# Retention layer: per-sequence state updates as four 32-row products side by side, spread amid and around the gate tiles, with the low parts of the gate weights last and the sample outputs in two steps

## What was changed

- The update products of a sequence are no longer eight with 64 rows (all 64 sample tokens, keys masked to the sequence) but two sets of four with 32 rows: the four sequences of a half lie in 32 rows, and head h has rows 32h to 32h + 31 of `KK` (keys) and `VV` (values), which ScalarE spreads. Set c holds the four heads for half c of the state's rows; the loads, semaphores and stores of a state go by the same halves, and `keys_of` is one multiplication by a per-row factor into one of two buffers.
- `SETS` places each set ahead of a gate tile or halfway through it.
- In the first tile of a gate unit the products with the high parts of the weights come first and those with the low part last; the low part is made in two halves (`low_half`).
- The sample outputs of sequences 0 to 3 are normalised with head 2, those of 4 to 7 with head 3. PSUM banks are assigned anew, and in the last gate unit two transposes stand ahead of a tile rather than behind it.

```diff
@@ -46,8 +46,8 @@
 IN_ORDER = (6, 7, 0, 1, 2, 3, 4, 5)
 STREAM = ([("in", u) for u in IN_ORDER] + [("cache", s) for s in range(NSEQ)]
           + [("out", u) for u in range(2)] + [("moe0", n) for n in range(3 * NE)]
-          + [("rin", u) for u in range(8)] + [("state", 0), ("rin", 8), ("state", 1), ("rin", 9), ("state", 2)]
-          + [("rin", 10), ("state", 3), ("state", 4), ("rin", 11), ("state", 5), ("state", 6), ("state", 7), ("rout", 0)]
+          + [("rin", u) for u in range(8)] + [("state", 0), ("rin", 8), ("state", 1), ("rin", 9), ("state", 2), ("state", 3)]
+          + [("rin", 10), ("state", 4), ("state", 5), ("rin", 11), ("state", 6), ("state", 7), ("rout", 0)]
           + [("rout", u) for u in range(1, 4)]
           + [("moe1", n) for n in range(3 * NE)])
 
@@ -110,7 +110,9 @@
         s = u % 6 if kind in ("moe0", "moe1") else PLACE[kind, u]
         if kind in ("moe0", "moe1") and s < 2 and u // 6 % 2 or (kind, u) in (PARTED[0], PARTED[2]):
             continue
-        total[s] += {"cache": 64, "state": 32}.get(kind, 16)
+        if kind == "state":
+            continue
+        total[s] += {"cache": 64}.get(kind, 16)
         out[kind, u] = total[s]
     return out
 
@@ -133,7 +135,10 @@
 RANK = [TILES.index(t) for t in range(3)]
 
 
-STATES = [(0, 1), (2, 3, 4), (5, 6, 7)]
+SETS = {(0, 0): ((1, 0), (1, 1)), (0, 1): (None, (2, 0)), (0, 2): ((2, 1), None),
+        (1, 0): (None, (3, 0)), (1, 1): ((3, 1), (4, 0)), (1, 2): ((4, 1), (5, 0)),
+        (2, 0): (None, (5, 1)), (2, 1): ((6, 0), (6, 1)), (2, 2): ((7, 0), (7, 1))}
+NO_SETS = (None, None)
 TURNS_O = [(0, 0), (1, 0), (0, 1), (1, 1), (0, 2), (1, 2), (2, 0), (2, 1), (2, 2), (3, 0), (3, 2), (3, 1)]
 
 
@@ -247,37 +252,39 @@
             if 0 < n <= 4:
                 take(("rturn", n - 1, t), 4 + (3 * n + t) % 2)
 
-    def state(s, last=False):
-        for j in range(8):
-            take(("update", s, j), ((5, 0, 1, 2) if last else (3, 4, 5, 2))[j % 4])
-
-    def head(h):
-        take(("inner", h), 0)
-        take(("rstate", h, 0), 1)
-        take(("rstate", h, 1), 2)
-        take(("ro", h, 0), 3)
-        take(("ro", h, 1), 4)
+    def update(s, c):
+        for h in range(RH):
+            take(("update", s, 4 * c + h), 2 + h)
 
     take(("sinner",), 1)
     take(("so", 0), 6)
+    update(0, 0)
+    take(("inner", 0), 1)
+    take(("rstate", 0, 0), 0)
+    update(0, 1)
+    take(("rstate", 0, 1), 1)
+    take(("ro", 0, 0), 7)
+    take(("ro", 0, 1), 1)
     take(("so", 1), 7)
-    head(0)
     for n in range(4):
-        take(("rin", 8 + n, 0), 0)
+        for t in range(3):
+            ahead, amid = SETS.get((n, t), NO_SETS)
+            if ahead:
+                update(*ahead)
+            take(("rin", 8 + n, t), (0, 1, 0)[t])
+            if amid:
+                update(*amid)
         if n < 3:
-            state(STATES[n][0])
-        take(("rin", 8 + n, 1), 1)
-        take(("rin", 8 + n, 2), 2)
-        if n < 3:
-            state(STATES[n][1])
-            head(n + 1)
-            for i in STATES[n][2:]:
-                state(i, True)
+            take(("inner", n + 1), 1)
+            for c in range(2):
+                take(("rstate", n + 1, c), 2 + c)
+            for t in range(2):
+                take(("ro", n + 1, t), 4 + t)
     for i, (n, t) in enumerate(TURNS_O):
-        take(("oturn", n, t), (5, 3, 4)[i % 3] if i < 4 else (6, 7, 3)[i % 3])
+        take(("oturn", n, t), 2 + i % 2 if i < 4 else (6, 7, 3)[i % 3])
     for u in range(2):
         for t in range(3):
-            take(("proj", 1, t, u), 2 * t + u)
+            take(("proj", 1, t, u), 2 * t + u if t else 1 - u)
     turn("x3")
     moe(1)
     return use
@@ -337,8 +344,8 @@
     c["qdecay"] = np.tile(qd.reshape(1, -1), (128, 1))
     kd = 255 - i[:, None, None] - 128 * np.arange(2)[None, :, None]
     c["kdecay"] = (np.exp(kd * lg[None, None, :]) * ks).reshape(128, -1)
-    k8 = np.exp((DSEQ - 1 - i % DSEQ)[:, None, None] * lg[None, None, :]) * ks
-    c["ksel"] = np.where((i[:, None] % SAMPLE // DSEQ == np.arange(NSEQ)[None, :])[:, :, None], k8, 0).reshape(128, -1)
+    k8 = np.exp((DSEQ - 1 - i % DSEQ) * lg[i // 32]) * ks
+    c["kmask"] = np.where(i[:, None] % 32 // DSEQ == np.arange(4)[None, :], k8[:, None], 0)
     pack = lambda names: np.concatenate([np.asarray(c[n], f).reshape(128, names[n]) for n in names], 1)
     return pack(COMMON), pack(ATTN_C), pack(RET_C)
 
@@ -532,7 +539,9 @@
         rst = part(3 * 20).rearrange("p (t j) -> p t j", t=3)
         innS = part(RH * 64).rearrange("p (h i) -> p h i", h=RH)
         at_kd = at[0]
-        kd = part(D).rearrange("p (h d) -> p h d", h=RH)
+        KD = part(512).rearrange("p (b d) -> p b d", b=2)
+        KK = part(512).rearrange("p (g d) -> p g d", g=2)
+        VV = slot(3)[:, LOW_X:SLOT].rearrange("p (g n) -> p g n", g=2)
         st_out = part(1024).rearrange("p (b n) -> p b n", b=2)
         here = at[0]
         RE = part(1024).rearrange("p (b n) -> p b n", b=2)
@@ -662,13 +672,8 @@
                 return arena[32 * n - 32:32 * n + 32, 0:512]
             return v[64:128, 2, n, :]
 
-        def update_of(j):
-
-            h, c = 2 * (j // 4) + j % 2, j // 2 % 2
-            return h, c, slice(64 * (j % 2), 64 * (j % 2) + 64)
-
         def state_rows(states, s, half):
-            return states[s, 2 * half:2 * half + 2].rearrange("h (c p) n -> p (h c) n", p=128)
+            return states[s, :, 128 * half:128 * half + 128, :].rearrange("h p n -> p h n")
 
         def gated_places(n, t):
 
@@ -714,6 +719,14 @@
                     dve.tensor_tensor(single(w), w, rounded(key)[:, k], ALU.subtract).then_inc(rin_low, 1)
                 return
             dve.tensor_tensor(single(weights(key)), weights(key), rounded(key), ALU.subtract).then_inc(low_ready, 1)
+
+        def low_half(dve, d, half):
+            key, k = PARTED[d], slice(KC // 2 * half, KC // 2 * half + KC // 2)
+            dve.wait_ge(high_ready, whole_parts(d) + KC // 2)
+            w = weights(key)[:, k]
+            last = dve.tensor_tensor(single(w), w, rounded(key)[:, k], ALU.subtract)
+            if half:
+                last.then_inc(low_ready, 1)
 
         def expert_slot(j):
             return slot(j).rearrange("p (k n) -> p k n", k=KC if j < 4 else 4)
@@ -817,7 +830,7 @@
                         else:
                             wait_let_go(sp, BEFORE[kind, u])
                         sp.dma_start(weights((kind, u))[:, 4 * half:4 * half + 4, :],
-                                     state_rows(A["state_ret"][0], u, half)).then_inc(landed[where], 16)
+                                     state_rows(A["state_ret"][0], u, half)).then_inc(state_in[u % 2][half], 16)
                     continue
                 wait_let_go(sp, BEFORE[kind, u])
                 if kind == "cache":
@@ -884,24 +897,25 @@
             pool.dma_start(arena[:, 0:sum(RET_C.values())], A["c_ret"]).then_inc(ret_c_in, 16)
             pool.dma_start(gain, A["ret_norm_gain"][0].rearrange("(c p) -> p c", p=128), allow_slow_non_contiguous=True).then_inc(gain_in, 16)
 
-            def store_state(s):
-                for half in range(2):
-                    wait_emptied(pool, "update", s, 4 * half + 3)
-                    pool.dma_start(state_rows(O["state_s"], s, half),
-                                   weights(("state", s))[:, 4 * half:4 * half + 4, :]).then_inc(state_stored[s][half], 16)
+            def store_half(s, half):
+                wait_emptied(pool, "update", s, 4 * half + 3)
+                pool.dma_start(state_rows(O["state_s"], s, half),
+                               weights(("state", s))[:, 4 * half:4 * half + 4, :]).then_inc(state_stored[s][half], 16)
 
             def store_prompt_state(h):
                 for c in range(2):
                     wait_emptied(pool, "rstate", h, c)
                     pool.dma_start(O["state_p"][h, c * 128:(c + 1) * 128, :], st_out[:, c, :]).then_inc(sto_stored[c], 16)
 
+            for half in range(2):
+                store_half(0, half)
             store_prompt_state(0)
             for n in range(3):
-                store_state(STATES[n][0])
-                store_state(STATES[n][1])
+                for t in range(3):
+                    for halves in SETS.get((n, t), NO_SETS):
+                        if halves:
+                            store_half(*halves)
                 store_prompt_state(n + 1)
-                for s in STATES[n][2:]:
-                    store_state(s)
 
             pool.wait_ge(go_ready, 8)
             pool.wait_ge(sample_go, 4)
@@ -1487,36 +1501,37 @@
                     last = pe.matmul(ps[0:64, h * 64:(h + 1) * 64], rkT[:, 2 * h + c, PROMPT:TOK], rqT[:, 2 * h + c, PROMPT:TOK],
                                      start=(c == 0), stop=(c == 1))
             last.then_inc(full(("sinner",)), 1)
-            so = [fill(("so", g)) for g in range(2)]
-
-            def state(s):
+            so = [bank[USE["so", g][0]] for g in range(2)]
```

(251 more changed lines are left out.)

## The computation

```python
def retention_chunk(state, q, k, v):
    ...
    inner = jnp.einsum('bihd,bjhd->bhij', q, k) * dmask[None]
    o = jnp.einsum('bhij,bjhv->bihv', inner, v) + \
        jnp.einsum('bihd,bhdv->bihv', q, state) * cross_decay[None, :, :, None]
    new_state = chunk_decay[None, :, None, None] * state + \
        jnp.einsum('bjhd,bjhv->bhdv', k * k_decay[None, :, :, None], v)
    return new_state.astype(state.dtype), o

def retention_output(o, g, gain, w_out):
    ...  # on: o normalised over its 512 values
    return (jax.nn.silu(g) * on) @ w_out
```

## Where the time went without the edit

| what | value |
|---|---|
| median of 3 runs | 1138.72 us (1137.93 to 1141.47) |
| profiled execution | 1137.17 us, span 1135.5 us |
| mean granted TensorE clock | 0.988 |
| TensorE busy | 1081.4 us (95%) |
| VectorE busy | 569.9 us (50%) |
| ScalarE busy | 329.8 us (29%) |
| DMA, mean over the span | 282 GB/s |
| chain that ended last | PE 84%, DVE 7%, DMA 5%, ACT 2% |

### Profiler output for the unedited kernel

How to read it: one execution, slowest core, us unless ns; L and a number is a source line. 1 busy time by engine, 2 the same in 40 slices (tenths; PEclk the granted TensorE clock), 3 DMA queues, 4 the chain that set the end, 5 groups by cost and what they waited for, 6 DMA issues and landing times.

```text
span 1135.5 us, 14387 instructions
## 1 busy us (share of the span) xinstructions
PE 1081.4 (95%) x5514; PEld 633.2 (56%) x5514; DVE 569.9 (50%) x1086; ACT 329.8 (29%) x535; POOL 42.6 (4%) x77
## 2 busy tenths in 40 slices
PE   7999999999999999998999999999999899999992
PEld 6877656645443434335888855555786443434330
DVE  6777586646223323229785346648748223233226
ACT  5335256414111111114444323316514111111111
POOL 1300000000000000000000001111000000000000
PEclk9999999999999999999999999999999999999996
DMA  9524281957499999993433478996548699999961
GB/s 326 163 90 171 108 304 70 374 209 285 188 429 403 431 428 428 428 409 125 148 128 103 143 259 303 367 338 265 202 179 334 267 428 379 431 427 431 427 290 47
DMA packets 62890, 319.72 MB, mean 282 GB/s; under 512 B 5026, under 2 KB 5058, under 8 KB 50418
## 3 DMA queue, kind: packets, MB, share of 16 engines
q1 hardware_dynamic: 54386, 288.93, 64.0%
q0 software_dynamic: 8160, 28.80, 6.9%
q10 hardware_dynamic: 288, 1.23, 0.3%
HBM read 296.05 MB, written 22.89 MB: 281 GB/s over the span
## 4 chain that ended last, share of the span: by engine, by line
PE 84%; DVE 7%; DMA 5%; ACT 2%; issue 1%; POOL 0%; SPq 0%; DVEq 0%; ACTq 0%; POOLq 0%
PE bank L1183 30%; PE bank L1015 18%; PE bank L1044 9%; DMA ring<-in_w_exp_up 4%; PE bank L975 4%; PE bank L1516 3%; PE bank L1250 2%; PE bank L987 2%; PE bank L988 1%; PE bank L1506 1%; PE bank L1533 1%; PE bank L1319 1%; PE bank L1418 1%; PE bank L1404 1%; PE bank L1145 1%
## 5 line engine op out<-in xcount | busy, mean ns | idle before, releaser
L1183 PE MATMUL bank<-ring_parts,XTt_parts 128*128 128x512 f32 x576 | 179.1, 396 | 2.0 <-DVE ring_parts L2253 0.9
L1183 PE MATMUL bank<-ring_parts 128*128 128x512 f32 x576 | 178.7, 392 | 1.0 <-DVE ring_parts L2246 1.0
L1015 PE MATMUL bank<-ring,XTt 128*64 128x512 f32 x768 | 168.7, 593 | 2.5 <-DMA ring<-in_w_exp_up 2.5
L1183 PEld LDWEIGHTS bank<-ring_parts,XTt_parts 128*128 128x128 f32 x576 | 105.9, 188 | 32.0 <-issue 9.6
L1183 PEld LDWEIGHTS bank<-ring_parts 128*128 128x128 f32 x576 | 107.2, 188 | 25.4 <-issue 2.2
L1044 PE MATMUL bank<-ring,arena 128*64 128x512 f32 x512 | 115.1, 602 | 1.8 <-DMA ring<-in_w_exp_down 1.8
L1015 PEld LDWEIGHTS bank<-ring,XTt 128*64 128x64 f32 x768 | 55.4, 137 | 109.3 <-issue 107.8
L2072 DVE TENSOR_TENSOR arena<-XTt,bank 128x512 f32<-128x512 f32 x16 | 17.3, 1081 | 194.8 <-PE bank L1015 194.8
L716 DVE TENSOR_TENSOR ring_parts<-ring,ring_parts 128x4096 fp32r<-128x4096 f32 x20 | 88.4, 4419 | 22.8 <-ACT ring_parts L700 22.8
L700 ACT ACTIVATE ring_parts<-ring 128x4096 fp32r<-128x4096 f32 (+1 forms) x29 | 84.4, 2913 | 13.1 <-DMA ring<-in_w_in_ret 6.7
L1685 ACT ACTIVATE arena<-bank 128x512 f32<-128x512 f32 (+6 forms) x116 | 53.5, 489 | 90.1 <-PE bank L1183 48.5
(11 more groups left out here) (262 smaller groups left out, 1278.6 us busy)
## 6 DMA issues: line engine op xcount, KB each, us to landing
ring<-in_w_exp_down SPq DMA_DIRECT2D x32, 2048.0 KB, 14.0
ring<-in_w_exp_up SPq DMA_DIRECT2D x32, 2048.0 KB, 15.0
ring<-in_w_exp_gate SPq DMA_DIRECT2D x16, 2048.0 KB, 14.4
arena<-in_w_exp_gate SPq DMA_DIRECT2D x16, 2048.0 KB, 19.9
ring<-in_w_in_ret SPq DMA_DIRECT2D x12, 2048.0 KB, 9.5
ring<-in_state_ret SPq DMA_DIRECT2D x16, 1024.0 KB, 6.7
out_state_s<-ring POOLq DMA_DIRECT2D x16, 1024.0 KB, 5.9
ring<-in_w_in_attn SPq DMA_DIRECT2D x5, 2048.0 KB, 8.4
```

The lines of the kernel that those rows point to most:

```text
L1015: last = pe.matmul(ps[64 * j:64 * j + 64, :], xs[:, k, x0:x0 + 64], w[:, k, :], start=(k == 0), stop=(k == KC - 1))
L1183: last = pe.matmul(ps[:, 0:width], x(t, a, k), w[c][:, k, 0:width], **at)
```

## Expected

TensorE's queue was taken to bound the stretch from 664 to 782 us, interrupted only by DVE evictions of update banks. 1138.7 - 23.6 + 7 = 1122; predicted 1121 us, 8 times in 10 between 1113 and 1130.

## Timing with the edit

New time over old: 0.986, so faster.

The changed kernel took 1123.14 us (median of 4 runs, 1122.86 to 1127.73), beside 1140.1 us for the kernel before in the same rounds: a ratio of 0.986, 95% interval 0.984 to 0.989. By the medians that is 17.0 us less, by the ratio 15.7 us. The profiled executions, one of each kernel, have spans of 1135.5 and 1121.2 us, 14.3 us apart.

What follows compares the result with a forecast made beforehand.

Steps and rivals of the forecast that it cites:

- the price of a set: Update products on TensorE: a set of four (8 instructions) takes about 0.9 us, 16 sets 14.4 us instead of 38.0.
- both limits: Update products: two 64-row products a pair at about 0.43 us, and after four banks the eviction rate, 0.61 us each.
- Nothing is added on TensorE: TensorE queue in the state stretch: the change was said to add no work there, so no cost was counted.
- The step on what is given back: State stretch: some 4 us of waits for states 5 and 7, 1 us each for three "ro" banks: 7 us.
- The step on the high parts first: First gate tile of a unit: starting on the high parts takes its wait for DVE away; no separate size given.
- The strongest other side: Update products: four 32-row products run one after another, a set 3.4 us, 17 us more, 1156 us; slower had 0.07.

## Review

### Why the prediction was right, and where its terms were off

The forecast was 1121 us, from 23.6 us taken off the update products and 7 us given back; the kernel took 1123.14 us. Direction, size and main mechanism were right. That the number came so close is in part luck: the price of a set (2.7 us) and what was left out (4.3 us) made the forecast too low, and the 5.2 us too many that were given back made up for most of it. The last line also went 1 us below its own sum of 1122 us without a reason.

**What made the kernel faster: four update products beside each other, with other TensorE work placed between the bursts while VectorE empties the banks.** Before, an update of one state took 4.75 us on TensorE: two 64-row products ran beside each other, and after four banks the queue went at the 0.61 us in which VectorE empties one. After, the same eight products take 2 x 1.07 us, with half a gate tile between most sets. Over eight states that is 38.0 against 17.1 us, 20.9 us less. Both halves of the change are needed for it. With the sets spread but only two products beside each other the kernel took 1140.55 us, with four beside each other but the two sets of a state in a row 1139.55 us, each the same as the kernel before (ratios 1.000 and 0.999, both intervals within 0.4%), and with neither 1148.65 us. Spread, TensorE's own time counts (1.92 instead of 1.07 us a set, 16 x 0.85 = 13.6 us). In a row, VectorE's does: the second set starts 3.8 us after the first, with 10.5 us of waits for banks. The two kernels with the sets in a row let a whole set wait until all four banks are empty, where the kernel before went bank by bank. That is most likely why the last one is 8 us slower than the kernel before; with four products beside each other it should matter for 2 us at most (an estimate), and it was not tried by itself. The prediction named both limits but added them into one saving, and did not say that either one alone would hold nearly all of it back.

**The step on the price of a set.** It was taken as 0.9 us, the rate of the 32-column products (16 instructions in 1.85 us). It measured 1.07 us: that term was 2.7 us too large over 16 sets. Eight instructions of this shape would take 3.44 us one after another (a full-size one of the prompt products takes 0.43 us), so four-way overlap gives 3.2 times the speed. The Trainium skill's page "TensorE: Matmul & The Clock Gate", section "Measured speedup vs the span model", has 3.07 times for four 32-row products of 512 columns; this trace agrees within 5%. Two row groups took 1.92 us, 1.8 times.

**What was left out.** "Nothing is added on TensorE" was wrong. The old-state products, cut into halves, cost 2 x 1.00 instead of 1.85 us a state (1.2 us more in all). Sixteen sets leave about 0.22 us each behind them in the next full-size product (16 gate matmuls take 3.88 us behind a set and 3.65 us otherwise), where only eight such joints stood before (8 x 0.22 = 1.8 us more). And the first set now stands ahead of the prompt product of head 0 and needs the masked sample scores, so TensorE waits for them 1.5 us instead of 0.2. Before, that product filled most of this wait; now it follows, 1.3 us more of the queue behind the masking.

**The step on what is given back.** It was put at 7 us, 4 us for state loads and 3 us for banks that ScalarE frees late. The trace of the changed kernel shows 1.3 us ahead of the first half of state 6, 0.5 us for the low part of the last gate unit's weights, and no wait for a bank of the prompt outputs. With half the bytes of most states moved, the stretch was 1.6 us shorter in the one profile, once matmuls at half clock were taken off, so the transfers cost about what the trace puts down to them. The reasoning that the stretch is short for its bytes (41.5 MB at about 400 GB/s, 104 us) bounds nothing here: the rate rose from 287 to 315 GB/s. What a state load waits for is the order of work in its slot: the chain follows an eviction, the store of that half (8.36 us) and then the load (6.50 us), which lands at 757.13 us, just as it is needed. There is little slack in that: with the two sets of a state in a row, TensorE waited 3.1 us for the last state.

The sum, over the stretch from the first masking of sample scores to the output projection: 20.9 - 1.2 (old-state products) - 1.8 (joints) - 1.3 (first set) - 1.3 (state load) - 0.5 (low part) = 14.8 us, and the stretch shrank from 164.5 to 149.7 us. So good an agreement is chance too: a wait of 0.3 us ahead of the last half-state is not in the sum.

**The step on the high parts first.** The prediction said that this part takes a wait for VectorE away. The kernel before had no such wait, since the products of a state stood between the prompt product and the next gate unit. With the sets moved into the tiles nothing stands there, and this part is what keeps a new wait from arising: with the low parts made first and waited for, the kernel took 1129.53 us, 6.4 us more. Its profile has waits of 3.5 us for the low parts and 1.0 us for a bank of the prompt outputs; its stretch is 4.9 us longer, and the rest lies where nothing was changed, so the part is worth nearer 5 us.

**The strongest other side,** that 32-row products do not overlap and the kernel takes 1156 us, did not occur: a set took 1.07 us and not 3.4.

The normalisation of the sample outputs in two steps was not tried by itself, nor was the smaller key product. TensorE waited for the key product at no place between 650 and 785 us in the kernel before, so that its 1.22 us shrank to 0.35 us took no wait away.

### What to carry to other kernels

Find which of two engines paces a burst before making either faster. Here a faster product gained nothing while the banks had to be emptied in one burst, spreading the bursts gained nothing while the product was slow, and together they gave 1.4%. The Trainium skill's page "TensorEngine Tiling (Array Packing)", section "PSUM Bottleneck", warns that after a four-fold speedup the copy out of PSUM may become the bottleneck; the kernel with four products beside each other and the two sets of a state in a row shows it, with 10.5 us of waits. The cure was other work of the same engine placed between the bursts: half a gate tile (2.95 us, or 2.05 us for the sample tile) and then 1.00 us of old-state products, against 2.5 us in which VectorE empties four banks. When work is moved out of a gap, look for what it was hiding there: here a 4.4 us preparation of weights came to the surface, which had to be split and its use put last (without that the kernel took 6.4 us more).

### What the runs showed of the hardware

A short wait can be followed by half the clock. With the two sets of a state in a row and four products beside each other, TensorE waited 2.2 us for banks at 750 us, and the windows of that trace (us, PE busy (x), PEld, DVE, ACT, POOL busy (x), PEclk, DMA share, GB/s) read:

```profile
745.00:750.00 5.00, 4.87 (x32) 1.75 (x30) 1.14 (x2) 3.78 (x5) 0.00 (x0) 1.00 0.84 313
750.00:752.00 2.00, 0.00 (x0) 0.00 (x0) 1.95 (x4) 0.00 (x0) 0.00 (x0) 0.98 0.01 2
752.00:754.00 2.00, 1.91 (x8) 0.55 (x8) 0.00 (x0) 0.00 (x0) 0.76 (x1) 0.50 0.23 88
```

The granted clock went from 1.00 to 0.50, from 2.4 to 1.2 GHz, and the set behind the wait took 2.09 us instead of 1.14. Waits of 1.65 us in the same trace (at 673 and 763 us) left it at 1.00. But the length of the wait does not decide it alone. With the sets in a row and two products beside each other, a wait of 1.38 us that ended at 757.49 us was followed by 0.50 from 760 to 762 us. At the head of the retention stretch, behind the wait for the sample scores, the profiles of four of the five experiments show such a dip (0.50 from 655 to 660 us in the run with half the state bytes, 0.50 from 660 to 665 us with two products beside each other and the sets spread), while the fifth, with a wait of 1.9 us, and the changed kernel, with 1.5 us, stay at 1.00 there. And in the expert stage of layer 0, where all these kernels have the same code, two executions waited 2.02 us for the same weights: with the low parts first the next 32 matmuls took 7.09 us, with the sets in a row and two products beside each other 8.78 us, at 0.66 from 495 to 500 us. The Trainium skill's page "TensorE: Matmul & The Clock Gate", section "What's actually happening", describes a gate with these two levels that follows how busy the engine has been; the rows agree in the levels. So a new wait can cost its own length and one to three microseconds behind it (1.6 to 3.3 us in the four profiles at the head of the stretch), in one execution and not in another.
